# Normed rows written ahead of a plain turn, in place of a product with a diagonal of row factors

### Which function is being tuned?

```python
def rmsnorm(x, g):
    xf = x.astype(jnp.float32)
    y = xf * lax.rsqrt(jnp.mean(xf * xf, axis=-1, keepdims=True) + EPS)
    return (y * g.astype(jnp.float32)).astype(x.dtype)

def adaln(x, g, shift, scale):
    return rmsnorm(x, g) * (1 + scale[:, None, :]) + shift[:, None, :]
...
    h = adaln(x, norm_pre_mix[i], sh_m, sc_m)
    # y: the Mamba mixer (i = 0) or the sparse attention (i = 1), then its output product
    x = x + g_m[:, None, :] * rmsnorm(y, norm_post_mix[i])
    h = adaln(x, norm_pre_ffn[i], sh_f, sc_f)
    x = x + g_f[:, None, :] * rmsnorm(swiglu(h, ffn_w_in[i], ffn_w_out[i]), norm_post_ffn[i])
```

### What was edited?

The squares' scratch tile becomes two tiles, one for even and one for odd blocks. When the root is there, ScalarE writes the block's rows times their factors over the squares, in two halves of 512 columns, and signals each; TensorE turns each half by a plain transpose with the identity as soon as it has been signalled. The diagonals are still written, behind the halves, in the one place whose stream is turned a second time, and that second turn still multiplies by them.

```diff
-    h_squares = place("h_squares", [P, D], at=ARENA)
+    h_scaled = [place("h_scaled0", [P, D], at=ARENA), place("h_scaled1", [P, D], at=ARENA + 57344)]
...
-        def turn_block(t, ready, factors=None):
-
-            if ready is not None:
+        def turn_block(t, ready, rows, factors=None, halves=False):
+
+            if ready is not None and not halves:
                 pe.wait_ge(ready, turns(ready))
             for j in range(2):
+                if halves:
+                    pe.wait_ge(ready, turns(ready))
                 pe.wait_ge(turned_free, turns(turned_free))
                 bank = 4 + (2 * t + j) % 4
                 for c in range(4):
-                    x = h[:, t, P * (4 * j + c):P * (4 * j + c) + P]
+                    x = rows[:, P * (4 * j + c):P * (4 * j + c) + P]
...
         def scaled(t):
-            turn_block(t, normed_ready, norm_diag)
+            turn_block(t, normed_ready, h_scaled[t % 2], halves=True)
...
+            pe.wait_ge(diag_kept, TB)
             for w in range(2):
                 for u in range(2):
-                    turn_block(2 * w + u, None, norm_diag)
+                    turn_block(2 * w + u, None, h[:, 2 * w + u, :], norm_diag)
...
-        def norm_factors(t):
+        def norm_factors(t, kept=False):
 
             act.wait_ge(h_ready, turns(h_ready))
-            nc.scalar.activation(h_squares[:], h[:, t, :], ACT.Square, scale=1.0 / 32,
+            rows = h_scaled[t % 2]
+            nc.scalar.activation(rows[:], h[:, t, :], ACT.Square, scale=1.0 / 32,
                                  accum_out=norm_squares[:, t:t + 1]).then_inc(norm_moments, 1)
             act.wait_ge(norm_root, turns(norm_root))
-            nc.scalar.activation(norm_diag[:, t, :], ident[:], ACT.Copy, scale=norm_rstd[:, t:t + 1]) \
-                .then_inc(normed_ready, 1)
+            for j in range(2):
+                c = slice(512 * j, 512 * j + 512)
+                nc.scalar.activation(rows[:, c], h[:, t, c], ACT.Copy, scale=norm_rstd[:, t:t + 1]) \
+                    .then_inc(normed_ready, 1)
+            if kept:
+                nc.scalar.activation(norm_diag[:, t, :], ident[:], ACT.Copy, scale=norm_rstd[:, t:t + 1]) \
+                    .then_inc(diag_kept, 1)
...
-        gated_ffn(0, following=modulation(4, 96))
+        gated_ffn(0, following=modulation(4, 96), kept=True)
```

More of the change, by code:

```diff
@@ L456, in build @@
     normed_ready = sem("normed_ready")
+    diag_kept = sem("diag_kept")
     convolved = sem("convolved")
@@ L911, in summed @@
         def summed(t):
-            turn_block(t, h_ready)
+            turn_block(t, h_ready, h[:, t, :])
         def scaled(t):
-            turn_block(t, normed_ready, norm_diag)
+            turn_block(t, normed_ready, h_scaled[t % 2], halves=True)
         def hidden_units(kc):
@@ L1971, in conv_ffn, with branch_blocks @@
                 act.wait_ge(hid_ready, turns(hid_ready, 2))
-        def branch_blocks(kc, home, squares, last=False, following=None):
+        def branch_blocks(kc, home, squares, last=False, following=None, kept=False):
             units = -(-kc // 4)
@@ L2002, in branch_blocks @@
             if following:
-                norm_factors(0)
-                norm_factors(1)
+                norm_factors(0, kept)
+                norm_factors(1, kept)
             act.wait_ge(marks, turns(marks))
@@ L2014, in branch_blocks @@
                 split(1)
-                norm_factors(2)
-                norm_factors(3)
+                norm_factors(2, kept)
+                norm_factors(3, kept)
                 modulated_block(acth, 2, *following)
@@ L2026, in modulation, with gated_ffn @@
             return (lambda c: gains[:, gain, c:c + 1]), (lambda c: modv[:, shift + c:shift + c + 1])
-        def gated_ffn(layer, last=False, following=None):
+        def gated_ffn(layer, last=False, following=None, kept=False):
             with turns.loop(act, FC // 2, PAIR | {hid_ready: 2, hid_value: 2}) as i:
@@ L2041, in gated_ffn @@
             load_gain("norm_post_ffn_2", layer)
-            branch_blocks(FC, by_block(branch_t), by_block(square_t)[0], last, following)
+            branch_blocks(FC, by_block(branch_t), by_block(square_t)[0], last, following, kept)
         def conv_pairs(pairs, first, to_tokens):
```

### What does the profiler show before the change?

The page is one execution under the profiler, slowest core; times in us unless marked ns, Lnnn a source line. Parts: engine busy times, 40 slices in busy tenths (PEclk is TensorE's granted clock), DMA queues, the critical chain, the costliest instruction groups (busy, mean ns, idle before and its releaser), DMA issues.

```text
span 2503.2 us, 32302 instructions
## 1 busy us (share of the span) xinstructions
PE 2417.6 (97%) x12424; PEld 1933.2 (77%) x12424; DVE 1278.7 (51%) x1560; ACT 1014.6 (41%) x1517; POOL 236.4 (9%) x344
## 2 busy tenths in 40 slices
PE   8989999999999989999999999999999999999998
PEld 6766788788887788786688888888865567888887
DVE  4667465677753365425735653324646554433323
ACT  4245423245552255436635333224434664433321
POOL 1111001000000000002202000001003441100000
PEclk9999999999999999999999999999999999999999
DMA  7800445246323222320024742333321112232232
GB/s 273 302 18 17 143 152 209 78 153 200 134 92 109 85 71 87 98 88 31 1 93 133 252 161 92 101 101 103 95 85 26 26 34 76 85 101 91 85 102 84
DMA packets 180242, 266.86 MB, mean 107 GB/s; under 512 B 8384, under 2 KB 128048, under 8 KB 180144
## 3 DMA queue, kind: packets, MB, share of 16 engines
q1 hardware_dynamic: 158688, 196.81, 24.1%
q0 software_dynamic: 15696, 60.30, 6.6%
q10 hardware_dynamic: 5760, 8.38, 0.9%
HBM read 259.17 MB, written 2.10 MB: 104 GB/s over the span
## 4 chain that ended last, share of the span: by engine, by line
PE 84%; DVE 7%; ACT 4%; issue 2%; POOL 1%; DMA 1%; DVEq 0%; ACTq 0%; POOLq 0%
PE ps L754 23%; PE ps L756 22%; PE ps L755 22%; PE ps L954 2%; PE ps L1361 2%; PE ps L1523 1%; DVE wlo L2394 1%; PE ps L1033 1%; PE ps L1405 1%; PE ps L1347 1%; ACT whi L1688 1%; DVE modulated L2470 1%; PE ps L1081 1%; DVE mraw L2408 1%; PE ps L1498 1%
## 5 line engine op out<-in xcount | busy, mean ns | idle before, releaser
L2394 DVE TENSOR_TENSOR wlo<-raw,whi 128x2048 fp32r<-128x2048 f32 x179 | 409.9, 2291 | 709.7 <-ACT whi L1688 709.7
L754 PE MATMUL ps<-acth,wlo 128*128 128x512 f32 (+1 forms) x1888 | 703.5, 373 | 32.1 <-DVE actl L2398 21.8
L756 PE MATMUL ps<-acth,whi 128*128 128x512 f32 (+1 forms) x1888 | 696.9, 369 | 0.0
L755 PE MATMUL ps<-actl,whi 128*128 128x512 f32 (+1 forms) x1888 | 696.9, 369 | 0.0
L1688 ACT ACTIVATE whi<-raw 128x2048 fp32r<-128x2048 f32 x179 | 341.8, 1910 | 547.1 <-PE ps L756 541.6
L754 PEld LDWEIGHTS ps<-acth,wlo 128*128 128x128 f32 x1888 | 358.1, 190 | 98.0 <-DVE actl L2398 15.9
L755 PEld LDWEIGHTS ps<-actl,whi 128*128 128x128 f32 x1888 | 358.5, 190 | 59.6 <-issue 1.2
L756 PEld LDWEIGHTS ps<-acth,whi 128*128 128x128 f32 x1888 | 358.0, 190 | 59.4
L754 PE MATMUL ps<-whi,hid_l 128*128 128x512 f32 x528 | 207.7, 393 | 5.2 <-DVE conv_t L2693 3.4
L756 PE MATMUL ps<-whi,hid_h 128*128 128x512 f32 x528 | 206.1, 390 | 0.0
L755 PE MATMUL ps<-wlo,hid_h 128*128 128x512 f32 x528 | 206.1, 390 | 0.0
(11 more groups left out here) (349 smaller groups left out, 3285.8 us busy)
## 6 DMA issues: line engine op xcount, KB each, us to landing
mraw<-in_mod_w POOLq DMA_DIRECT2D x48, 1024.0 KB, 5.4
raw<-in_ffn_w_in SPq DMA_DIRECT2D x44, 1024.0 KB, 4.9
raw<-in_ffn_up SPq DMA_DIRECT2D x22, 1024.0 KB, 4.9
raw<-in_ssm_w_in SPq DMA_DIRECT2D x20, 1024.0 KB, 5.1
raw<-in_ffn_w_out SPq DMA_DIRECT2D x20, 1024.0 KB, 4.9
raw<-in_sb_win SPq DMA_DIRECT2D x11, 1024.0 KB, 5.1
raw<-in_ffn_down SPq DMA_DIRECT2D x10, 1024.0 KB, 4.9
raw<-in_xa_wkv SPq DMA_DIRECT2D x8, 1024.0 KB, 5.2
```

Of the source, the lines that this page charges most:

```text
L754: nc.tensor.matmul(o, ll, rh, start=start, stop=False, skip_group_check=True)
L755: nc.tensor.matmul(o, lh, rl, start=False, stop=False, skip_group_check=True)
L756: return nc.tensor.matmul(o, lh, rh, start=False, stop=stop, skip_group_check=True)
L2394: nc.vector.tensor_tensor(wlo[:, slot, :], raw[:, slot, :], whi[:, slot, :].bitcast(F32), ALU.subtract) \
```

### How long did it take before?

| | |
|---|---|
| median of 3 runs | 2503.47 us (2503.13 to 2505.82) |
| span of the profiled execution | 2503.2 us |
| TensorE busy | 2417.6 us, 97% |
| VectorE busy | 1278.7 us, 51% |
| ScalarE busy | 1014.6 us, 41% |
| GpSimd busy | 236.4 us, 9% |
| chain that ended last | PE 84%, DVE 7%, ACT 4% |

### What happened to the run time?

Change in run time: +0.65%.

The changed kernel took 2520.5 us (2517.6 to 2521.4), the kernel before 2503.3 us beside it: a ratio of 1.0065, 95% interval 1.0052 to 1.0078. The span grew from 2503.2 to 2518.9 us.

A forecast was written before the change was run, and what follows sets the result against it. The prediction took ScalarE's chain into TensorE's waits at four places as the bound; 6 + 2.4 + 1.6 gave 10 us, taken as 8 for early turns: 2511 us, between 2502 and 2517.

The forecast's parts named there:

- the sum of 10 us: Over the four places: 6 us ahead of weight splits, 2.4 us ahead of ScalarE's modulation, 1.6 us for diagonals.
- ScalarE's longer writes: In each of four places, two blocks' writes ahead of the first weight split add 1.5 us, 6 us in all.
- TensorE's saving: Plain turns save TensorE 0.9 us per block, some 14 us; around the first two blocks it only reaches its wait sooner.
- The rival: If TensorE's order ends most waits, its 14 us come back less some 6: 2495 us; chance of faster 0.17.
- the price of a half: Each 128x512 ScalarE write about 0.59 us, from its squares of that size; two replace a 0.40 us write per block.
- The deduction for halves: From the sum of 10 us the forecast takes 8, as the split in halves lets some turns begin early.
- The 0.9 us given back ahead of the second restart: Blocks 2 and 3 add 1.5 us ahead of ScalarE's modulation; the earlier turn returns 0.9, leaving 0.6, 2.4 in all.
- The diagonals kept in one place: In one place the diagonals are written as well, four times 0.40 us, adding 1.6 us.

### Why the prediction had the direction and missed the size

The prediction said 2511 us, between 2502 and 2517, slower; 2520.5 us was measured, 17.2 us more than before where 8 were forecast. Two parts of the miss lie in the forecast's sum: its price of ScalarE's writes was too low, and it took 2 us off for nothing. With the delays measured in the last place put in for all four, the sum of 10 us becomes some 12.5, an estimate (4 times 1.86 and 0.97, and 1.2). The rest has no term in the sum: in the traces the four places lost 15.9 us, and TensorE's clock fell in them.

In each place TensorE waits twice: for the features of blocks 0 and 1, then for those of blocks 2 and 3. A restart is its first product behind such a wait.

**The main cause was as forecast: ScalarE's longer writes stand on the chain that TensorE waits for.** In each of the four places two blocks' factors stand ahead of ScalarE's weight split, and VectorE's low part, the column scaling and TensorE's next product follow one on another. With the change the split came 1.87 us later behind the block's squares in the last place, and TensorE's first restart 1.86 us later. With ScalarE's added time alone (a dead copy of 128x880 behind each diagonal, TensorE still multiplying by diagonals) the kernel took 2517.3 us beside 2505.4 us before, a ratio of 1.0044 (1.0027 to 1.0061), where the change's is 1.0065: 11.8 us of the change's 17.2. Both restarts of the last place came nearly where the change has them, 1.84 and 2.79 us later than before.

**TensorE's saving was rightly counted as worth little.** The prediction said that its 14 us would mostly only bring it to its wait sooner. With the plain turn alone, the row factors left out of the products, the kernel took 2504.7 us beside 2505.4 us, and in the last place the first wait grew from 1.32 to 3.10 us while the restart stayed at 15.18 us behind the squares. TensorE's busy time fell by 10.8 us in that run, and nothing of it showed in the time. The rival, that the turns' 14 us come back on the whole, fell.

**The step that failed first was the price of a half.** The prediction took 0.59 us from ScalarE's squares of 128x512, so 0.75 us more for each block, 1.5 us ahead of the first split and 0.6 us ahead of the second restart. But those squares read PSUM (TensorE's output memory) with a constant scale; the halves read SBUF (the working memory) and take their scale from a column of factors, and measured 0.716 us each, 1.34 us for two. A copy of the same size from SBUF with a constant scale took 0.63 us in the trace of before (it writes another type), so the larger part of the difference seems to go with the column of factors; no run isolates it. Two halves cost 0.94 us more for a block than the diagonal's 0.40 us. It gave 1.86 us at the first restart and 0.97 us more at the second, the same with the clock held at 1.00 by dead products (products whose result is overwritten).

The Trainium skill, "ScalarE: Activation LUTs", section "What ACT_TABLE_LOAD costs", gives 186 ns and 0.833 ns for each column, 93 ns more for each operand that is a pointer to a column, and an overlap of 93 ns between neighbours. An estimate from that page is 706 ns for a half; the trace agrees, 716 ns.

**The deduction for halves was wrong.** From its own sum of 10 us the prediction took 2 off because halves let some turns begin early. They gave nothing that the runs show: the chain into the first wait runs through ScalarE's weight split and not through the turn, and with ScalarE's added time alone, where no turn was split or shortened, the second restart of the last place came 2.79 us later, against 2.83 with the change.

**The 0.9 us given back ahead of the second restart was right in size, but not for the stated reason.** Blocks 2 and 3 put some 1.87 us more on ScalarE, and 0.97 of it reached the restart. The prediction put the difference down to the earlier turn. In the trace of before, ScalarE itself waited 0.76 us there for TensorE's turn, and the longer writes filled that wait; with ScalarE's added time alone they did so too.

**The diagonals kept in one place were sized well:** 1.6 us forecast, some 1.2 us measured. The first restart there came 2.46 us later instead of 1.86, and the second lost 1.56 us more instead of 0.97.

**One term was missing: TensorE's clock.** With both parts of the change TensorE comes to the wait about 1.8 us sooner and leaves it 1.86 us later. The wait in the last place grew from 1.32 to 4.96 us, and behind it the granted clock was 0.50 (1.2 GHz); behind the second wait of 2.15 us it was 0.66 in the mean. With ScalarE's cost alone the first wait was 3.16 us and with the plain turn alone 3.10 us, and behind both the clock stayed at 1.00 there. The half clock behind the first wait cost nothing in the last place, because ScalarE's chain ended the next wait anyway: with dead products in the first wait alone the clock behind it was 1.00 and the second restart stayed within 0.02 us. The half clock behind the second wait cost 1.47 us there, as dead products in both waits showed (2.84 us for the place instead of 4.31).

The Trainium skill, "TensorE: Matmul & The Clock Gate", section "Why this matters for your kernels", tells to keep gaps between bursts of matmuls short, since the clock falls in them; the trace agrees for the 4.96 us wait, and not for the waits of 3.16 and 3.10 us in the last place of the two runs with one part alone.

**What stays open.** Two stretches whose code the change leaves alone moved by -4.3 and +4.1 us in the profiled execution. The mean granted clock moved with them, from 0.99 to 1.00 in the first and from 0.99 to 0.97 in the second; what put the half clock there wasn't isolated. Dead products in both waits gave 1.5 us back in three places up to the weight split behind their second restart, but one of these lost it again further on, the first place became 3.5 us worse, and the kernel took 2520.9 us. What the clock costs the whole kernel is therefore not settled by a time. It is bounded from one side: with both waits filled one execution had a mean granted clock of 0.993, beside 0.994 before, and its span was still 13.8 us longer. ScalarE's added time alone cost 11.8 us by the medians, and 7 to 9 us between executions at the same clock of 0.993 (one of them with the added time).

### What carries over to other kernels?

When work moves from a busy engine to a less busy one, ask in the stretch itself which engine ends the wait: here TensorE was 97% busy over the kernel and the one that waited where the change acted, so the engine at 41% set the time. Price a new instruction from a row with the same operands, a scale from a column included, not only with the same shape. And where a wait gets longer at both ends, look at the granted clock behind it.

### What did the runs show of the hardware that was not expected?

Neither part of the change dropped TensorE's clock in the last place, and both together halved it: waits of 3.16 and 3.10 us left no half clock there, one of 4.96 us did. Yet in the second and third places waits of 3.10 to 3.18 us, with either part alone, were followed by 0.66 to 0.68 in the mean of 5 us, so a wait of that length goes either way. 38 dead products in the 4.96 us wait held the clock at 1.00 behind it in the last place. In the first place, with both waits filled, three stretches of 5 us stood at 0.66 to 0.68 a little further on.
